# Six operations of the last three layers in other places of their engine's order, and the first four chunks of a layer in half tiles

### What is the reference?

```python
def second_block(x, mem, ...):            # x comes from the two layers of first_block
    h = rms_norm_2(x, mix_norm_pre[l])
    proj = h @ w_in[l]
    q, kc, vc, ksl, vsl, kw, vw, gt, pin, u, v = jnp.split(proj, IN_SPLITS, axis=-1)
    ...
    out_a = nsa_mixer(q, kc, vc, ...)     # compressed, selected and windowed scores, 4 blocks of 128 queries
    out_b = pool_mixer(pin, pool_w[l], pool_scale[l])
    out_c = sgu_mixer(u, v, ...)
    mix = jnp.concatenate([out_a, out_b, out_c], axis=-1) @ w_out[l]
    x = x + rms_norm_2(mix, mix_norm_post[l])
    h = rms_norm_2(x, mem_norm_pre[l])
    m = rms_norm_2(mem, mem_norm_kv[l])
    x = x + rms_norm_2(memory_attention(h, m, wq, wk, wv, wo), mem_norm_post[l])
    h = rms_norm_2(x, ffn_norm_pre[l])
    x = x + rms_norm_2(conv_ffn(h, w_up[l], conv_w[l], conv_b[l], w_down[l]), ffn_norm_post[l])
    return x
```

### Which lines change?

- `first_four`: the third and fourth chunk of a layer are computed one half tile (three matmuls into one bank) behind each tile, and nine half tiles follow the last tile; `norm_sum` stands behind the fifth of those nine. It runs at the start of three layers.
- The transposes of the position rows go ahead of the wait for the norm's scale on TensorE, and their copies ahead of the GELUs on ScalarE.
- The value rows of the first block of tokens go ahead of the wait for all banks; the compressed scores go ahead of the value rows of the second.
- VectorE reads the compressed scores two score reads earlier.
- The first chunk of the mixer's output product takes tiles 4 to 7 first and waits for the attention's tiles after that.
- The first chunk of the memory layer's output product waits tile by tile.
- Before the last projection both halves of the weight split go one place earlier, on ScalarE ahead of the last GELUs and on VectorE ahead of the last but one tile.

```diff
@@ -683,9 +683,9 @@
                 st["chunk"] += 1
                 return (st["chunk"] - 1) % 4
 
-            def all_out():
-
-                for c in range(st["chunk"] - 4, st["chunk"]):
+            def all_out(but=0):
+
+                for c in range(st["chunk"] - 4 - but, st["chunk"] - but):
                     pe.wait_ge(*taken(c))
 
             def chunk(weights, kt, rhs, n_rhs, first=True, last=True):
@@ -697,22 +697,24 @@
                     mm.then_inc(chunk_done, 1)
                 return mm
 
-            def product3(o, a_hi, a_lo, b_hi, b_lo, release=False):
-
-                for k in range(KD):
-                    pe.matmul(o, a_hi(k), b_hi(k), start=(k == 0), stop=False)
+            def product3(o, a_hi, a_lo, b_hi, b_lo, release=False, tiles=range(KD), tile_wait=None):
+
+                for k in tiles:
+                    if tile_wait is not None:
+                        tile_wait(k)
+                    pe.matmul(o, a_hi(k), b_hi(k), start=(k == tiles[0]), stop=False)
                     pe.matmul(o, a_hi(k), b_lo(k), start=False, stop=False)
-                    mm = pe.matmul(o, a_lo(k), b_hi(k), start=False, stop=(k == KD - 1))
+                    mm = pe.matmul(o, a_lo(k), b_hi(k), start=False, stop=(k == tiles[-1]))
                     if release and k < KD - 1:
                         mm.then_inc(tile_used, 1)
                 return mm
 
-            def chunk3(slot, c, at=None, release=False):
+            def chunk3(slot, c, at=None, release=False, tiles=range(KD), tile_wait=None):
 
                 b = take_bank(at)
                 product3(psum[b][:, :], lambda k: w_hi[:, slot, k * 256 + c:k * 256 + c + P],
                          lambda k: w_lo[:, slot, k * 256 + c:k * 256 + c + P],
-                         lambda k: h_hi[:, k, :], lambda k: h_lo[:, k, :], release).then_inc(chunk_done, 1)
+                         lambda k: h_hi[:, k, :], lambda k: h_lo[:, k, :], release, tiles, tile_wait).then_inc(chunk_done, 1)
 
             def rows3(t, w, n, c=0):
 
@@ -746,14 +748,23 @@
                         later = [take_bank(None) for _ in range(2)]
                         slab1 = next_slab()
                     if k:
-                        high_products(slab1, later, k - 1)
-                        low_products(slab1, later, k - 1)
-                    if k == KD - 1:
-                        norm_sum()
+                        half_tile(slab1, later, k - 1)
                     pe.wait_ge(h_ready, parts + k + 1)
                     low_products(slab, first, k)
-                high_products(slab1, later, KD - 1)
-                low_products(slab1, later, KD - 1)
+                for n in range(KD - 1, 2 * KD):
+                    half_tile(slab1, later, n)
+                    if n == KD + 3:
+                        norm_sum()
+
+            def half_tile(slab, banks, n):
+
+                k, side = n // 2, n % 2
+                b, w = banks[side], slice(k * 256 + P * side, k * 256 + P * side + P)
+                pe.matmul(psum[b][:, :], w_hi[:, slab, w], h_hi[:, k, :], start=(k == 0), stop=False)
+                pe.matmul(psum[b][:, :], w_hi[:, slab, w], h_lo[:, k, :], start=False, stop=False)
+                mm = pe.matmul(psum[b][:, :], w_lo[:, slab, w], h_hi[:, k, :], start=False, stop=(k == KD - 1))
+                if k == KD - 1:
+                    mm.then_inc(chunk_done, 1)
 
             def high_products(slab, banks, k):
 
@@ -1125,13 +1136,13 @@
                     mm = pe.transpose(psum[6 + h // 4][:, c0:c0 + NC], prob_T[r, h % 4, qi * P:(qi + 1) * P], ident[r, r])
             mm.then_inc(turn_done, 2)
             first_four(16)
+            pe.wait_ge(turn_in, 48)
+            pe.transpose(psum[4][:, 0:64], pos_rows[0:64, :], ident[0:64, 0:64]).then_inc(turn_done, 1)
             pe.wait_ge(rms_ready, 2 * st["layer"])
             for t in range(NT):
                 mm = pe.transpose(psum[6][:, t * P:(t + 1) * P], rs[:, t * P:(t + 1) * P], ident)
             mm.then_inc(rs_turned, 1)
             wide_rows()
-            pe.wait_ge(turn_in, 48)
-            pe.transpose(psum[4][:, 0:64], pos_rows[0:64, :], ident[0:64, 0:64]).then_inc(turn_done, 1)
             for h in range(4):
                 mm = pe.transpose(psum[5][:, h * P:(h + 1) * P], spatial_rows[:, h, :], ident)
             mm.then_inc(turn_done, 1)
@@ -1176,7 +1187,6 @@
             pool_product(1)
             chunk3(pos, P)
             pe.wait_ge(pool_out, 2)
-            all_out()
             v_slab = next_slab()
             v_rows_out = taken(st["chunk"])[1]
 
@@ -1188,6 +1198,9 @@
                 product3(psum[b][:, 0:256], lambda k: h_hi[:, k, tok_t], lambda k: h_lo[:, k, tok_t],
                          wide3(v_slab)[0], wide3(v_slab)[1]).then_inc(chunk_done, 1)
                 st["chunk"] += 1
+
+            value_rows(0)
+            all_out(1)
 
             def compressed_scores():
                 pe.wait_ge(sgu_done, 2)
@@ -1250,8 +1263,9 @@
                     if s < len(steps):
                         scores(s, p)
                     if s == 0:
-                        value_rows(p)
-                        if p == 1:
+                        if p:
+                            value_rows(p)
+                        else:
                             compressed_scores()
                     if s >= 2 and p == 0:
                         block_values(s - 2, len(blocks(s - 2)) - 1)
@@ -1261,7 +1275,10 @@
                             if n:
                                 block_values(s - 1, n - 1)
             block_values(len(steps) - 1, len(blocks(len(steps) - 1)) - 1)
-            pe.wait_ge(attT_out, NT)
+
+            def attended(k):
+                if k == 0:
+                    pe.wait_ge(attT_out, NT)
 
             st["lo"] += 4
             pe.wait_ge(out_ready, st["lo"])
@@ -1269,7 +1286,10 @@
             def mix_proj(c):
                 if c % 2 == 0:
                     st["slot"] = next_slab()
-                chunk3(st["slot"], P * (c % 2))
+                if c == 0:
+                    chunk3(st["slot"], 0, tiles=(4, 5, 6, 7, 0, 1, 2, 3), tile_wait=attended)
+                else:
+                    chunk3(st["slot"], P * (c % 2))
                 if 3 <= c < 7:
                     pe.wait_ge(mem_scaled, 1)
                     for k in (2 * c - 6, 2 * c - 5):
@@ -1323,8 +1343,11 @@
                     pe.wait_ge(mpT_out, m + 1)
                     for c in range(2):
                         chunk(lambda t: mem_v[:, t, HD * h + P * c:HD * h + P * c + P], MT, lambda t: mem_probT[:, 2 * (h % 2) + t, :], S)
-            all_out()
-            for n in range(4):
+            heads_out = st["chunk"] - KD
+            mem_slab = next_slab()
+            chunk3(mem_slab, 0, tile_wait=lambda k: pe.wait_ge(*taken(heads_out + k)))
+            chunk3(mem_slab, P)
+            for n in range(3):
                 pair3()
             out_sum()
 
@@ -1729,6 +1752,14 @@
                     ins = act.activation(cmp_kv[64:128, kind, g, 0:W], own_d[:, 16:S], ACT.Copy)
             act.wait_ge(rs_turned, 1)
             act.activation(small[:, 13:17], psum[6][:, :].rearrange("p (t c) -> p t c", t=NT)[:, :, 0], ACT.Copy).then_inc(rs_col_ready, 1)
+            act.wait_ge(turn_done, 3)
+            for f in range(2):
+                r = slice(64 * f, 64 * f + 64)
+                pos = psum[4][r, 0:64].rearrange("d (k l) -> d k l", k=2)[:, :, 16 * f:16 * f + 16]
+                for g in range(2):
+                    ins = act.activation(cmp_kv[r, :, g, W:S], pos, ACT.Copy)
+            ins.then_inc(kv_ready, 1)
+            act.sem_inc(turn_out, 1)
             for c in range(2):
                 act.wait_ge(sgu_scaled, c + 1)
                 act.activation(sgu_u[:, c, :], sgu_u[:, c, :], GELU)
@@ -1737,14 +1768,6 @@
             for t in range(NT):
                 out_of_bank(sgu_v[:, t, :], GELU, scale=rs_col(t))
             split_hi(MIX0 + 4)
-            act.wait_ge(turn_done, 3)
-            for f in range(2):
-                r = slice(64 * f, 64 * f + 64)
-                pos = psum[4][r, 0:64].rearrange("d (k l) -> d k l", k=2)[:, :, 16 * f:16 * f + 16]
-                for g in range(2):
-                    ins = act.activation(cmp_kv[r, :, g, W:S], pos, ACT.Copy)
-            ins.then_inc(kv_ready, 1)
-            act.sem_inc(turn_out, 1)
             split_hi(MIX0 + 6)
 
             def hidden_out(kind):
@@ -1902,6 +1925,8 @@
             def pair_act(jj, last=False, first=False):
                 if not last and not first:
                     split_hi(FF1 + 2, plan[FF1 + 2]["arrived"] + 16 * jj, plan[FF1]["end"] + 4 * jj)
+                if last:
+                    split_hi(FOUT)
                 for n in range(2):
                     act.wait_ge(ff_conv, 4 * jj + n + 1)
                     act.activation(ff_gate[:, n, :], ff_gate[:, n, :], ACT.Gelu_apprx_tanh).then_inc(ff_gelu, 1)
@@ -1913,7 +1938,6 @@
```

(6 more changed lines are left out.)

### What does the profiler show before the change?

The page is one execution under the profiler, slowest core; times in us unless marked ns, Lnnn a source line. Parts: engine busy times, 40 slices in busy tenths (PEclk is TensorE's granted clock), DMA queues, the critical chain, the costliest instruction groups (busy, mean ns, idle before and its releaser), DMA issues.

```text
span 1932.6 us, 26572 instructions
## 1 busy us (share of the span) xinstructions
PE 1850.4 (96%) x10566; PEld 1473.4 (76%) x10566; DVE 1068.9 (55%) x1785; ACT 710.7 (37%) x1293; POOL 149.9 (8%) x65
## 2 busy tenths in 40 slices
PE   7989999999999999999999899999998999999998
PEld 5778888787887788888887776348885778888786
DVE  4548656586636544545544555542515488777434
ACT  4543544535534212121234424553404432222323
POOL 0033323323002000000000000000000000000000
PEclk9989999999999999999999899989999999999998
DMA  5412222222134232332323260003422213322321
GB/s 181 78 34 66 55 67 66 55 68 54 47 131 120 87 107 89 97 98 89 106 88 102 49 131 22 1 20 111 131 87 66 87 48 105 109 87 87 109 71 60
DMA packets 178832, 157.92 MB, mean 82 GB/s; under 512 B 32625, under 2 KB 175534, under 8 KB 178698
## 3 DMA queue, kind: packets, MB, share of 16 engines
q1 hardware_dynamic: 168779, 152.80, 25.9%
q0 software_dynamic: 1248, 3.19, 1.1%
q10 hardware_dynamic: 8704, 0.53, 0.3%
HBM read 152.77 MB, written 3.73 MB: 81 GB/s over the span
## 4 chain that ended last, share of the span: by engine, by line
PE 86%; DVE 8%; ACT 3%; issue 2%; DMA 1%; SPq 0%; DVEq 0%; ACTq 0%
PE bank L703 13%; PE bank L705 13%; PE bank L704 13%; PE bank L787 5%; PE bank L789 5%; PE bank L788 5%; PE bank L695 4%; PE bank L855 4%; PE bank L857 3%; PE bank L856 3%; PE bank L1244 2%; PE bank L762 1%; PE bank L960 1%; PE bank L763 1%; PE bank L769 1%
## 5 line engine op out<-in xcount | busy, mean ns | idle before, releaser
L1375 ACT ACTIVATE w_hi<-ring 128x2048 fp32r<-128x2048 f32 x122 | 233.4, 1913 | 578.7 <-PE bank L705 395.5
L703 PE MATMUL bank<-h_hi,w_hi 128*128 128x512 f32 x1056 | 416.0, 394 | 11.5 <-DVE arena L2306 4.5
L704 PE MATMUL bank<-h_lo,w_hi 128*128 128x512 f32 x1056 | 413.4, 392 | 0.0
L705 PE MATMUL bank<-h_hi,w_lo 128*128 128x512 f32 x1056 | 413.2, 391 | 0.0
L1944 DVE TENSOR_TENSOR w_lo<-ring,w_hi 128x2048 fp32r<-128x2048 f32 x99 | 226.6, 2289 | 294.0 <-ACT w_hi L1375 294.0
L703 PEld LDWEIGHTS bank<-h_hi,w_hi 128*128 128x128 f32 x1056 | 199.9, 189 | 58.3 <-issue 6.3
L705 PEld LDWEIGHTS bank<-h_hi,w_lo 128*128 128x128 f32 x1056 | 199.8, 189 | 42.2
L704 PEld LDWEIGHTS bank<-h_lo,w_hi 128*128 128x128 f32 x1056 | 200.1, 189 | 41.7 <-issue 0.2
L2646 POOL TENSOR_TENSOR w_lo<-ring,w_hi 128x2048 fp32r<-128x2048 f32 x23 | 105.4, 4583 | 1269.6 <-ACT w_hi L1375 1174.7
L787 PE MATMUL bank<-h_hi,w_hi 128*128 128x512 f32 x432 | 170.5, 395 | 3.0 <-DVE arena L2606 2.3
L789 PE MATMUL bank<-h_hi,w_lo 128*128 128x512 f32 x432 | 168.7, 391 | 0.0
(11 more groups left out here) (402 smaller groups left out, 2526.6 us busy)
## 6 DMA issues: line engine op xcount, KB each, us to landing
ring<-in_sc_w_in SPq DMA_DIRECT2D x32, 1024.0 KB, 5.4
ring<-in_gdn_w_in SPq DMA_DIRECT2D x24, 1024.0 KB, 5.4
ring<-in_w_up SPq DMA_DIRECT2D x22, 1024.0 KB, 5.1
ring<-in_gdn_w_out SPq DMA_DIRECT2D x8, 1024.0 KB, 5.2
ring<-in_sc_w_out SPq DMA_DIRECT2D x8, 1024.0 KB, 5.2
ring<-in_w_down SPq DMA_DIRECT2D x8, 1024.0 KB, 5.3
ring<-in_w_in SPq DMA_DIRECT2D x4, 1024.0 KB, 5.7
ring<-in_w_mk SPq DMA_DIRECT2D x4, 1024.0 KB, 5.4
```

Of the source, the lines that this page charges most:

```text
L703: pe.matmul(o, a_hi(k), b_hi(k), start=(k == 0), stop=False)
L704: pe.matmul(o, a_hi(k), b_lo(k), start=False, stop=False)
L705: mm = pe.matmul(o, a_lo(k), b_hi(k), start=False, stop=(k == KD - 1))
L1375: act.activation(w_hi[:, plan[n]["pair"], :], ring[:, n % 2, :], ACT.Copy).then_inc(w_hi_ready, 1)
```

### What were the times without the change?

| | |
|---|---|
| time, median of 3 runs | 1938.75 us (1931.35 to 1946.43) |
| profiled execution | 1934.44 us, span 1932.6 us |
| TensorE busy | 1850.4 us (96%) |
| VectorE busy | 1068.9 us (55%) |
| ScalarE busy | 710.7 us (37%) |
| granted TensorE clock, mean | 0.971 of full speed |
| chain that ended last | TensorE 86%, VectorE 8%, ScalarE 3%, issue 2%, DMA 1% |

### What was expected?

It took TensorE, busy 96% of the span, as the bound: 17.7 us of waits removed, 4 us returning on VectorE, some 3 us more gained, counted as 17 us. Predicted 1922 us, 8 times in 10 between 1911 and 1933.

### What happened to the run time?

The edit saved 1.6% of the run time.

The kernel after took 1907.59 us (median of 4 runs, 1905.22 to 1910.22) against 1941.28 us before (4 runs, 1931.35 to 1946.43), a ratio of 0.9836 (95% interval 0.9805 to 0.9866): 1.6% faster, below the forecast range.

A forecast was written before the change was run, and what follows sets the result against it.

The forecast's parts named there:

- TensorE bounds the kernel and its idle time is what can be won: Whole kernel: TensorE is busy for 96% of the span, so only its idle time can be won.
- The first two of the four chunks now end well before the last two: Layer starts: first two banks finish 27 matmuls ahead instead of 6, giving 6.8 us of cover against 1.5.
- the waits of 4.5 and 3.7 us: TensorE's waits for the scaled bank, convolution layer 4.5 us and feed-forward start 3.7 us; both should nearly go.
- The waits of 3.2, 2.1, 1.9 and 2.3 us: TensorE's waits at scaled probabilities (3.2), position transposes (2.1), memory output (1.9) and last projection (2.3 us), claimed to go.
- Six listed waits: TensorE's waits of 3.7, 4.5, 3.2, 2.1, 1.9 and 2.3 us, claimed as 17.7 us together.
- 4 return on VectorE: Part of the saving comes back as waits on VectorE, an estimate of 4 us.
- The value rows, the ready tiles and the clock: Value rows before the bank wait, ready mixer tiles and the 0.91 clock where TensorE idled: some 3 us saved.
- The strongest way to be slower: First four chunks: 9 matmuls a tile, not 12; TensorE idles, clock falls, score reads held up: about 1944 us; slower by over 1%: 0.05.

### Why it came out faster than forecast

The main cause of the outcome: TensorE bounds the kernel, and the change takes 17.7 us of its idle time away and, through that, about as much again in time that its matmuls lost at half clock, the lower of the two levels (1.2 GHz instead of 2.4). In the traces the four layers behind the first went from 1310.7 to 1276.4 us, 17.7 of it idle time and 16.6 busy time of the same matmuls; their time at half clock went from 58.2 to 20.4 us.

Point by point:

- *TensorE bounds the kernel and its idle time is what can be won.* The first half is right: its share of busy time rose from 96% to 97%, and the time fell by 1.6%. The second half is wrong: busy time could be won as well, and made up 16.6 of the 34.3 us.
- *The first two of the four chunks now end well before the last two, so the weight split and the norm's scale are done in time.* Right: the waits of 4.5 and 3.7 us behind them became 0.2 us and nothing. With this part alone the kernel took 1924.73 us, against a median of 1940.3 us in 24 runs of the kernel before.
- *The waits of 3.2, 2.1, 1.9 and 2.3 us go.* Mostly: 1.5 and 1.0 us stay of the first and last. Two that the forecast did not name, of 1.9 us for the transposed scale and 1.2 us behind the mixer's four chunks, went too.
- *Six listed waits make 17.7 us, of which 4 return on VectorE.* That the measured fall of idle time is also 17.7 us, net, is luck. The six gave about 15.0 us; the 2.7 us that stayed and 2.0 us of new waits for a weight split make 4.7 against the 4. Four waits outside this sum gave 5.5 us more (1.9, 1.2, 1.4 and 1.0).
- *The value rows, the ready tiles and the clock give some 3 us back.* This is the step that failed. The two waits in that term, 1.0 us at the value rows and 1.4 at the tiles, went, which left it 0.6 us for the clock; the clock measured 16.6 us of busy time. The forecast read the clock in 20 us at the feed-forward start, 0.91 on average, which stayed at 0.91: the low clock in it is that of the layer's entry. In the 8 us around the end of the wait of 3.7 us, 6 us after that stretch, it was 0.79 before; there it is 1.00 after. The mixer, where the mean was 0.94 over 299 us, was not priced. There the clock's mean rose to 0.99 and the busy time fell by 13.0 us.
- *The strongest way to be slower, TensorE overtaking the norm's tiles in half-tile steps.* It did not come: the waits for these tiles are 10.1 us in three places before and after. The convolution layer fell by 5.7 us and the feed-forward layer by 7.3.

That the clock hangs on the waits was shown apart from them: with nothing moved, and 64 matmuls that nobody reads placed in six waits of the kernel before, it took 1927.65 us against 1940.3 (ratio 0.9921, 0.9891 to 0.9951), and its slowest run was faster than the fastest of the 24 beside it. Behind the convolution layer's four chunks the wait then ended 7.35 us after the norm sum, as before, but the clock stayed at 1.00 where it had been 0.70 and 0.87. This agrees with the Trainium skill, "TensorE: Matmul & The Clock Gate", section "What's actually happening", which says that "the default state is throttled, and activity releases the throttle".

The parts add up: the mixer's moves alone, the four chunks alone and the earlier memory output and last projection alone save 13.8, 14.9 and 5.5 us behind the first layer, the whole change 34.2. Not every wait was worth clock. With the memory layer's wait of 1.9 us gone, its busy time grew by 1.5 us; but the kernel with the four chunks alone, and that wait in place, had the same 3.4 us at half clock, ahead of the wait. So that growth is not to be put down to the removed wait.

Not settled is the attention's end. Half clock there took 17.1 us before and none after. But it took 10.2 us in two other traces with the attention in the order of before (one of them with the very same mixer), 6.8 us in one with the order of after, and none with the waits filled. At half of the 17.1 us, up to 8.5 of the mixer's 13.0 us may therefore be chance of the profiled execution.

### What carries over to other kernels?

Where TensorE is the bound, read the granted clock in windows of a few microseconds behind every wait, and price a wait as itself plus half of the half-clock time that follows it; here the second was as large as the first. To learn what the clock is worth before reordering anything, fill the waits with matmuls into a bank that nobody reads. What that gives is clock alone, less what the filling overruns: here 15.9 us of it took the place of 12.4 us of idle time. A wait need not go altogether: cut from 2.3 to 1.0 us, the one ahead of the last projection had no half clock behind it any more. And read the clock behind the wait itself, not in a stretch nearby.

### What did the hardware show that was not expected?

- More work made the kernel faster: 64 matmuls whose results go unused, 15.9 us of busy time, took 12.7 us off the median.
- Waits of 1.9 us (before the transposed scale), 1.2 us and 2.1 us (before the compressed sums) in the mixer's first 50 us came with two falls of the clock before the change, one behind the first two waits and one behind the third, 10.2 us at half; with these three waits filled the clock stayed at 1.00 through the same stretch.
- The first layer has the same code in all six kernels and took 603.9, 604.9, 609.4, 610.7, 611.5 and 612.3 us in their traces, with granted clocks of 0.95 to 0.97. Two spans can therefore differ by 8 us with no cause in a change; the comparison behind that layer is the cleaner one. The Trainium skill, "TensorE: Matmul & The Clock Gate", section "What's actually happening", says that the point at which the clock changes shifts between runs of one kernel. The traces agree: this layer had between 41 and 65 us at half clock, and a fall of 10.2 us near 490 us stands in three of the six.
